# Block mask added on VectorE, the second layer's normalized input rebuilt in halves, and gate sums and residual selection moved, in a two-layer hybrid decoder kernel

**Profile.** One profiled execution on the slowest core, in us unless ns is written; L12 is line 12 of the kernel. 1 busy time (PEld: TensorE's weight loads), 2 busy tenths in 40 slices (PEclk: granted clock), 3 DMA queues, 4 the chain that ended last, 5 costly groups with the idle time before them and its releaser, 6 DMA issues.

```text
span 235.9 us, 3258 instructions; the slowest of 8 cores (226.7 to 235.9 us)
## 1 busy us (share of the span) xinstructions
PE 213.7 (91%) x1181; PEld 146.7 (62%) x1181; DVE 156.6 (66%) x309; ACT 111.2 (47%) x193; POOL 30.1 (13%) x60
## 2 busy tenths in 40 slices
PE   0199699999999999999799999998999699999993
PEld 0046377688886855888587788867687268534330
DVE  0339820987769966998996989998687589211202
ACT  2383302754571707585286854533473595512200
POOL 4499300200300000000000100001100000080000
PEclk9997769999999999999999999999998778888887
DMA  6999999999999999688982099369999999999001
GB/s 152 281 331 338 332 345 333 349 333 343 343 274 314 349 333 331 263 313 235 325 261 115 0 267 289 158 176 333 263 318 411 321 345 338 340 340 332 6 0 44
DMA packets 9551, 64.12 MB, mean 272 GB/s; under 512 B 1088, under 2 KB 1216, under 8 KB 2240
## 3 DMA queue, kind: packets, MB, share of 16 engines
q1 hardware_dynamic: 7920, 56.89, 72.5%
q10 hardware_dynamic: 1008, 4.94, 6.7%
q0 software_dynamic: 608, 2.10, 2.9%
HBM read 63.66 MB, written 0.26 MB: 271 GB/s over the span
## 4 chain that ended last, share of the span: by engine, by line
PE 81%; DMA 10%; DVE 3%; ACT 2%; SPq 2%; issue 1%; ACTq 0%; DVEq 0%
PE bank L585 47%; PE bank L612 11%; DMA raw<-ada_first 10%; PE bank L714 3%; PE bank L806 2%; PE bank L759 2%; PE bank L777 2%; PE bank L531 2%; PE bank L706 2%; PE bank L696 2%; SPq L397 1%; PE bank L548 1%; PE bank L762 1%; PE bank L625 1%; PE bank L796 1%
## 5 line engine op out<-in xcount | busy, mean ns | idle before, releaser
L1118 DVE TENSOR_TENSOR low<-raw,w_hi 128x1024 fp32r<-128x1024 f32 x40 | 47.3, 1228 | 4.5 <-ACT w_hi L852 4.4
L585 PE MATMUL bank<-w_hi,h_hi 128*128 128x512 f32 x120 | 50.0, 417 | 0.0
L585 PE MATMUL bank<-low,h_hi 128*128 128x512 f32 x120 | 47.9, 399 | 0.0
L585 PE MATMUL bank<-w_hi,h_lo 128*128 128x512 f32 x120 | 47.8, 398 | 0.0
L852 ACT ACTIVATE w_hi<-raw 128x1024 fp32r<-128x1024 f32 x40 | 39.9, 1056 | 7.0 <-PE bank L585 6.2
L585 PEld LDWEIGHTS bank<-w_hi,h_hi 128*128 128x128 f32 x120 | 23.3, 194 | 8.3 <-issue 3.8
L585 PEld LDWEIGHTS bank<-low,h_hi 128*128 128x128 f32 x120 | 23.2, 193 | 5.2
L585 PEld LDWEIGHTS bank<-w_hi,h_lo 128*128 128x128 f32 x120 | 23.4, 195 | 4.3
L1186 DVE SCALAR_TENSOR_TENSOR ada_row<-raw,c_pad,ada_row 128x512 f32<-128x512 f32 x28 | 19.4, 758 | 0.0
L852 ACT ACTIVATE ada_row<-bank 128x256 f32<-128x256 f32 (+1 forms) x12 | 5.4, 453 | 28.2 <-PE bank L531 16.1
L612 PE MATMUL bank<-raw,bx_kt 128*64 128x512 f32 x64 | 17.6, 700 | 0.2 <-ACT bx_kt L852 0.2
(11 more groups left out here) (251 smaller groups left out, 332.1 us busy)
## 6 DMA issues: line engine op xcount, KB each, us to landing
raw<-weights SPq DMA_DIRECT2D x28, 1024.0 KB, 15.7
raw<-ada SPq DMA_DIRECT2D x16, 1024.0 KB, 11.3
raw<-ada_first SPq DMA_DIRECT2D x8, 1024.0 KB, 22.2
act<-x_t SPq DMA_DIRECT2D x2, 1024.0 KB, 9.5
act<-weights ACTq DMA_DIRECT2D x1, 1024.0 KB, 7.1
act<-ln_gb POOLq DMA_DIRECT2D x2, 512.0 KB, 15.3
pt_a<-weights ACTq DMA_DIRECT2D x1, 1024.0 KB, 18.5
vals_probs<-weights ACTq DMA_DIRECT2D x1, 1024.0 KB, 11.4
```

Source lines behind the costliest of these rows:

```text
L585: last = pe.matmul(b[:, :], lhs, rhs, start=first and i == 0 and n == 0, stop=final and i == KH - 1 and n == 2)
L1118: return v_e.tensor_tensor(dst, whole, hi.bitcast(F32), ALU.subtract)
```

**Timings so far.**

| what | value |
|---|---|
| time, median of 2 runs | 237.52 us |
| profiled execution: time | 237.62 us |
| its span, slowest core (core 5) | 235.9 us |
| spans of the eight cores | 226.7 to 235.9 us |
| mean granted TensorE clock, cores 0, 1, 4, 5 | 0.926 to 0.932 |
| mean granted TensorE clock, cores 2, 3, 6, 7 | 0.966 to 0.977 |
| TensorE matmul busy | 213.7 us, 91% |
| VectorE busy | 156.6 us, 66% |
| ScalarE busy | 111.2 us, 47% |
| chain that ended last | TensorE 81%, DMA 10%, VectorE 3%, ScalarE 2% |

**Reference program.**

```python
def _rms_norm(x, g, eps=1e-6):
    xf = x.astype(jnp.float32)
    y = xf * lax.rsqrt(jnp.mean(xf * xf, axis=-1, keepdims=True) + eps)
    return (y * g.astype(jnp.float32)).astype(x.dtype)

# _moba, block-sparse causal attention, 8 heads of 64, after QK-norm
        l_sel = jnp.where(vmask[..., None], l_sel, NEG).reshape(b, h, MOBA_Q_CHUNK, topk * MOBA_BLOCK)
        l_own = jnp.einsum('bhqd,bhkd->bhqk', qc, k_own).astype(jnp.float32) * scale
        l_own = jnp.where(kpos[None, :] <= qpos[:, None], l_own, NEG)
        p = jax.nn.softmax(jnp.concatenate([l_sel, l_own], axis=-1), axis=-1).astype(v.dtype)
...
def _odd_mixer(h, w_in, w_out, ln_g, ln_b, ws, bs):
    u, v, z = jnp.split(h @ w_in, [C_WIDTH, 2 * C_WIDTH], axis=-1)
    u = jax.nn.gelu(u)
    v = (_layer_norm(jax.nn.gelu(v)) * ln_g + ln_b).astype(h.dtype)
...
    y = u * sg.reshape(b, s, C_WIDTH) * jax.nn.silu(z)
    return y @ w_out

def reference(x, c, ...):
    cs = jax.nn.silu(c)
    for layer in range(DEPTH):
        mod = cs @ ada_w[layer] + ada_b[layer]
        shift, scale, gate = jnp.split(mod, 3, axis=-1)
        h = _rms_norm(x, ln_g[layer]) * (1.0 + scale[:, None, :]) + shift[:, None, :]
        y = _even_mixer(h, ...) if layer % 2 == 0 else _odd_mixer(h, ...)
        x = x + gate[:, None, :] * y
    return x
```

**Modification.** The block mask is no longer added by TensorE (a bfloat16 matmul with an identity, for each head); VectorE adds it in the instruction that takes the row maximum. `ada` 6 moves behind `gemm` 15, next to `ada` 7. The squares of the second half of x1 are summed by VectorE. `xn1` is written in two halves, each with its transposes; VectorE writes all eight 128-column parts of `h1`, ScalarE copies each to its high part, and `gemm` 16 and 17 (`high_first`) make all high-by-high products first, then high by low weights, then the low part of `h1`. Job `split` 17 moves behind the second half, and `xsel` from behind the transposes to ahead of `gemm` 30.

```diff
--- before.py
+++ after.py
@@ -93,15 +93,15 @@
             ("adv", 4, 1, 0), ("mpv", 3), ("gemm", 11, 1), ("mnt",), ("p", 4), ("p", 5), ("adv", 4, 1, 1),
             ("ptr", 3), ("ptr", 4), ("ptr", 5), ("mnv",), ("mstat",), ("gemm", 11, 2), ("s", 6), ("s", 7),
             ("mnorm",), ("gemm", 11, 3), ("p", 6), ("early", 22), ("mod", 4), ("pv", 0), ("ptr", 6), ("p", 7),
-            ("hbt",), ("ptr", 7), ("y", 4, 8), ("pv", 1), ("early", 24), ("ada", 6), ("mod", 5), ("pv", 2),
+            ("hbt",), ("ptr", 7), ("y", 4, 8), ("pv", 1), ("early", 24), ("mod", 5), ("pv", 2),
             ("pv", 3), ("y", 0, 2), ("gemm", 12, 0), ("y", 2, 4), ("gemm", 13, 0), ("split", 14), ("split", 15),
-            ("split", 16), ("gemm", 14, 0), ("gemm", 15, 0), ("x1",), ("ada", 7), ("h1t", 0), ("split", 17),
-            ("h1t", 1), ("xsel",), ("gemm", 16, 0), ("early", 21), ("split", 18), ("split", 19), ("gemm", 17, 0),
+            ("split", 16), ("gemm", 14, 0), ("gemm", 15, 0), ("ada", 6), ("x1",), ("ada", 7), ("h1t", 0),
+            ("h1t", 1), ("split", 17), ("late",), ("gemm", 16, 0), ("early", 21), ("split", 18), ("split", 19), ("gemm", 17, 0),
             ("gemm", 18, 0), ("plain", 23), ("gemm", 19, 0), ("gemm", 20, 0), ("gemm", 21, 0), ("gemm", 22, 0),
             ("vnorm",), ("plain", 25), ("gemm", 23, 0), ("gemm", 24, 0), ("plain", 26), ("plain", 27),
             ("gemm", 25, 0), ("spat",), ("gemm", 26, 0), ("plain", 28), ("plain", 29), ("plain", 30),
             ("gemm", 27, 0), ("z1",), ("gate1",), ("z1t", 0), ("z1t", 1), ("plain", 31), ("gemm", 28, 0),
-            ("gemm", 29, 0), ("gemm", 30, 0), ("gemm", 31, 0)]
+            ("gemm", 29, 0), ("xsel",), ("gemm", 30, 0), ("gemm", 31, 0)]
 
 
 SCHED = plan()
@@ -162,7 +162,7 @@
             if job[0] in one:
                 engine = one[job[0]]
             else:
-                engine = ("act", "dve")[job[1] % 2] if job[0] == "ptr" else ("dve", "act")[job[1] % 2]
+                engine = ("act", "dve")[job[1] % 2] if job[0] == "ptr" else "h1"
             made.append((job, 4 + work % 4, engine))
             work += 1
     return made
...
@@ -316,7 +315,7 @@
         y_exact, y_hi_ready, y_ready = sem("y_exact"), sem("y_hi_ready"), sem("y_ready")
         x1_ready, ss1_ready, var1_ready, ln1_ready, xn1_ready = (sem("x1_ready"), sem("ss1_ready"), sem("var1_ready"),
                                                                  sem("ln1_ready"), sem("xn1_ready"))
-        h1_pair = sem("h1_pair")
+        h1_exact = sem("h1_exact")
         v_hat = sem("v_hat")
         h1_hi_ready, h1_ready, v_var, v_ln, v_ready = (sem("h1_hi_ready"), sem("h1_ready"), sem("v_var"), sem("v_ln"),
                                                        sem("v_ready"))
@@ -333,7 +332,10 @@
 
         def after_emptied(eng, label):
 
-            eng.wait_ge(emptied[EMPTIER[label]], EMPTY[label])
+            if EMPTIER[label] == "h1":
+                eng.wait_ge(h1_exact, 4 * label[1] + 4)
+            else:
+                eng.wait_ge(emptied[EMPTIER[label]], EMPTY[label])
 
         def fresh(pe, label):
 
...
@@ -567,6 +566,9 @@
                 tokens = slice(P * OWN, T) if layer == 0 and mat == "in" else slice(0, P)
                 if name in WHOLE:
                     tokens = slice(P * g, P * g + P)
+                if name == "cv0":
+                    high_first(w, b, hi, lo)
+                    return
                 for i in (i for a in parts for i in (2 * a, 2 * a + 1)):
                     k = KH * kh + i
                     if g == 0 and i % 2 == 0:
...
@@ -591,6 +591,27 @@
                 elif g == 3 or name not in WHOLE:
                     last.then_inc(part_done, 1)
 
+            def high_first(w, b, hi, lo):
+
+                for n in range(3):
+                    for i in range(KH):
+                        k = KH * HALVES[w][1] + i
+                        if n == 0:
+                            pe.wait_ge(w_hi_ready, 2 * w + i // 2 + 1)
+                            pe.wait_ge(h1_hi_ready, k + 1)
+                            lhs, rhs = h1_hi, hi
+                        elif n == 1:
+                            if i % 2 == 0:
+                                low_ready(pe, w, i // 2)
+                            lhs, rhs = h1_hi, lo
+                        else:
+                            if i % 2 == 0:
+                                pe.wait_ge(h1_ready, k // 2 + 1)
+                            lhs, rhs = h1_lo, hi
+                        last = pe.matmul(b[:, :], lhs[:, k, :], rhs[:, i, :], start=IS_FIRST[w] and n == 0 and i == 0,
+                                         stop=IS_LAST[w] and n == 2 and i == KH - 1)
+                last.then_inc(psum_ready if IS_LAST[w] else part_done, 1)
+
             def paired(w, b):
 
                 (name, _, _, _, _), kb = HALVES[w]
@@ -749,18 +770,13 @@
             def scores(h):
                 if h % 2:
                     return
-                pe.wait_ge(mask_ready, 1)
-                pe.wait_ge(consts, 3)
                 after_emptied(pe, ("qt",))
                 after_emptied(pe, ("kt", h // 2))
                 for e in range(2):
                     b = fresh(pe, ("s", h + e))
                     r = slice(DA * e, DA * e + DA)
-                    pe.matmul(b[:, :], qt[r, h // 2, :], kt[r, h // 2, :], start=True, stop=False,
-                              tile_position=(DA * e, 0))
-                for e in range(2):
-                    pe.matmul(bank(("s", h + e))[:, :], ident_bf[:, :], mask_bf[:, :, :].rearrange("p s q -> p (s q)"),
-                              start=False, stop=True).then_inc(psum_ready, 1)
+                    pe.matmul(b[:, :], qt[r, h // 2, :], kt[r, h // 2, :], start=True, stop=True,
+                              tile_position=(DA * e, 0)).then_inc(psum_ready, 1)
 
             def probs_turned(h):
                 pe.wait_ge(p_ready, h + 1)
@@ -782,7 +798,7 @@
             def h1_turned(half):
 
                 b = fresh(pe, ("h1t", half))
-                pe.wait_ge(xn1_ready, 1)
+                pe.wait_ge(xn1_ready, half + 1)
                 for q in range(4):
                     last = pe.transpose(b[:, P * q:P * q + P], xn1[:, CH * half + P * q:CH * half + P * q + P],
                                         col("turn", 0, P))
@@ -896,11 +912,10 @@
                 name = HALVES[w][0][0]
                 if not IS_LAST[w]:
                     return
-                if name in ("y0a", "y0b"):
-                    cc = int(name == "y0b")
-                    act_e.wait_ge(x1_ready, cc + 1)
-                    nc.scalar.activation(x1_sq[:, CH * cc:CH * cc + CH], xres[:, CH * cc:CH * cc + CH], ACT.Square,
-                                         accum_out=nrm[:, 0, cc:cc + 1]).then_inc(ss1_ready, 1)
+                if name == "y0a":
+                    act_e.wait_ge(x1_ready, 1)
+                    nc.scalar.activation(x1_sq[:, 0:CH], xres[:, 0:CH], ACT.Square,
+                                         accum_out=nrm[:, 0, 0:1]).then_inc(ss1_ready, 1)
                 if name in ON_DVE:
                     return
                 if name in ("bz", "cz"):
@@ -1062,23 +1077,9 @@
                 nc.scalar.preload_act_table_set("gelu_apprx_tanh_and_others")
 
             def h1_high(half):
-                ks = [slice(4 * half + 2 * n, 4 * half + 2 * n + 2) for n in range(2)]
-                if half:
-
-                    b = product(act_e, ("h1t", half))
-                    act_e.wait_ge(mod_ready, 6)
-                    for q in range(4):
-                        k = 4 * half + q
-                        ins = nc.scalar.activation(h1[:, k, :], b[:, P * q:P * q + P], ACT.Identity,
-                                                   bias=mod[:, 1, k:k + 1], scale=gain[:, 1, k:k + 1])
-                    ins.then_inc(emptied["act"], 1)
-                    after_emptied(act_e, ("h1t", half))
-                for n in range(2):
-                    if half == 0 and n == 0:
-                        act_e.wait_ge(h1_pair, 1)
-                    elif half == 0:
-                        after_emptied(act_e, ("h1t", half))
-                    copy(h1_hi[:, ks[n], :], h1[:, ks[n], :]).then_inc(h1_hi_ready, 1)
+                for k in range(4 * half, 4 * half + 4):
+                    act_e.wait_ge(h1_exact, k + 1)
+                    copy(h1_hi[:, k, :], h1[:, k, :]).then_inc(h1_hi_ready, 1)
 
             def v_rsqrt():
                 nc.scalar.preload_act_table_set(LNEXP)
@@ -1237,6 +1238,10 @@
                     after_emptied(dve, (name, 0))
                     dve.wait_ge(late_in, 16)
                     v_e.tensor_tensor(xres[:, cc], xres[:, cc], tmp[:, cc], ALU.add).then_inc(x1_ready, 1)
+                    if name == "y0b":
+                        dve.wait_ge(x1_ready, 2)
+                        v_e.tensor_tensor_reduce(out=x1_sq[:, cc], in0=xres[:, cc], in1=xres[:, cc], scale=1.0, scalar=0.0,
```

(51 more changed lines are left out.)

**Estimate beforehand.** TensorE was taken to set the pace, busy 61.24 of 62.00 us from 120 to 182 us, then the chain to h. Terms -1.8 - 1.85 - 0.7 + 1.0 = -3.35 us gave 234.2 us, range 232.2 to 236.6.

**Outcome.** The kernel needs nearly the same time, 0.4% less.

The changed kernel takes 236.17 us (median) against 237.11 us for the kernel before in the same rounds, a ratio of 0.996 with a 95% interval from 0.9941 to 0.998: 0.9 us faster, where 3.35 us were forecast. Ratios, and means over cores, use only executions in which neither half of the cores fell behind at a lower clock. The profiled execution of the changed kernel takes 235.74 us; its slowest core is now core 3 with a span of 234.0 us. All eight cores now show a mean granted clock of 0.919 to 0.937 in this execution. On a second chip, which grants its cores about 0.97, the same kernel ran at 1.0004 (0.9968 to 1.0039) of the kernel before: no difference.

What follows compares the result with a forecast made beforehand.

Steps and rivals of the forecast that it cites:

- the term for the gate sums: Ada 6, 1.85 us on the chain, moves behind gemm 15 into a wait of some 4.2 us; nearly all 1.85 won.
- The mask: Four pairs of mask products leave TensorE's path, about 2.2 us; VectorE's add gives back some 0.4, leaving 1.8 us won.
- The feared doubling of the instruction: Strongest counter-case: VectorE's add and maximum takes about twice 0.69 us, delaying splits and probabilities; kernel near 238.5 us, no faster.
- The chain to h: Second layer, before gemm 16: it starts near 188 instead of 190.08 us; split 17's delay returns most; 0.7 us won.
- The residual selection: Its 1.91 us leaves the place ahead of gemm 16; ahead of gemm 30, TensorE-bound, it costs about 1.0 us.

**Why the prediction missed most of its size.**

**The main cause.** The change was forecast to save 3.35 us and saved 0.9; its 236.17 us lie near the upper end of the range, 232.2 to 236.6. What failed is the term for the gate sums: half of the sums for the second layer's gate were moved behind gemm 15, into the wait for the normalized input, and "nearly all of the 1.85" us was to be won. The term counted what TensorE does and not whether the data is there. The DMA engines were already at a share of 1.00 from 165 to 203 us, at 327 to 342 GB/s, before the change. Work that starts 3 us sooner then meets loads that do not. With the moved sums put back to their old place the kernel ran at 0.9969 of the kernel before, the changed kernel at 0.996, so the move was worth 0.2 us, give or take 0.8.

The supply of loads is shown as the cause on chips that grant TensorE about 0.97 of its clock. On one of them the changed kernel gained nothing (ratio 1.0004), and the gate sums' products waited 0.8 to 2.3 us for their load on all eight cores. Leaving out two of the loads, 2 MB, ended these waits on every core and took 3.6 us from the kernel (0.985), and with those two loads left out the moved sums were worth 2.2 us (0.985 against 0.9944 with the sums back). On another such chip, with all loads in place and one of them issued later, the moved sums brought no gain (1.003 against 0.9984 with the sums back). On the chip granted 0.93, where the 0.9 us was measured, the same cause is likely but not shown, as the loads were not left out there. Its traces have the waits: with the selection of the residual rows moved into the wait before gemm 17, the sums' products waited 0.5 to 2.8 us on seven cores. In the changed kernel itself they waited on three cores, none of them the slowest, with the sums put back on none, and with only the mask changed, where the sums also stand at their old place, on one core, for 0.8 us.

**Why the slowest of eight cores hides it.** In the profiled execution of the changed kernel the slowest core, core 3, had no such wait of its products, and it shows most of the forecast. Against core 5, the slowest of the kernel before: 117.03 against 120.42 us from the 72 products near 50 us to gemm 12; 11.85 against 11.81 us for gemm 12 to 15; 14.35 against 14.61 us from there to gemm 18, and 36.32 against 35.26 us from gemm 18 to the last product. (Gemm 18 begins halfway through the 48 products of gemm 16 to 19 in the kernel before.) That sums to 2.55 us saved; 0.64 us of it was lost because core 3 began the 72 products that much later, so the spans are 234.0 and 235.9 us. The metric is the slowest of eight cores, though, and a wait for a load strikes a different core each time: in one execution of a variant a core that waited 2.79 us for the last gate load ended at 236.1 us, the seven others by 233.1. On the chip of 0.97 where the slowest core gained nothing, the mean span of all eight cores still fell from 229.1 us to 228.2, so the average core did gain.

**The mask: right.** Forecast 1.8 us, measured alone 1.5 us (ratio 0.9935). The products it removes took 2.2 us. The maximum with the mask takes 0.70 us, about as before, plus 0.14 us to read out, and VectorE, busy 20.6 of 22 us from 140 to 162 us where it was busy 20.0 before, is now what the slowest core's chain runs through. That the rest went there is likely and was not tested. The feared doubling of the instruction did not occur.

**The chain to h: mechanism right, size off.** The forecast said that the first product of gemm 16 comes 2 us earlier and that the split of block 17, moved behind the parts of h1, gives most of it back. Both are in the trace: 6.1 us instead of 8.0 from the end of gemm 15 to that product, then gemm 17 waits for its weights, so that gemm 16 and 17 take 8.2 us instead of 6.6, and gemm 18 begins only 0.25 us earlier in relation, not 0.7. With that split's work all but removed, on a chip granted 0.97, the kernel ran at 0.9958 of the kernel before, where the changed kernel on another such chip had 1.0004. That is about half of the 1.9 us of idle time and not clear of noise. The next blocks' weights had not landed: ScalarE of the slowest core waited 2.0 us for them.

**The residual selection: right.** Forecast at 1.0 us of cost in its late place. It takes 1.05 us there; placed between gemm 16 and 17, where TensorE idles anyway, the kernel was 1.0 us faster than the changed one (0.9917 against 0.996, but the intervals overlap, so this is not clear of noise).

**The sum again.** With these figures the terms are 1.5 for the mask, 0.2 for the gate sums, 0.25 for the chain to h and -1.0 for the selection, 0.95 us in all beside 0.9 measured. As the mask and the sums are known to 0.5 and 0.8 us only, that the total fits so closely is partly luck.

**Loads are one pool.** The Trainium skill, DMA: Bandwidth & Descriptors, section "Issuing engines are not separate DMA queues", says that transfers started from SyncE, ScalarE or GpSimd share the same DMA engines and interleave. The traces agree: with ScalarE's load of one late block issued at about 177 instead of 164 us, the products' wait for the gate load was gone on seven of eight cores, but ScalarE of all eight cores waited 0.7 to 4.9 us for weights that SyncE loads, with no gain (1.003).

**What to carry to other kernels.**

Before work is moved forward or into a gap, look at the DMA share of the same stretch: where it is at 1.00, the loads that the work needs set a second schedule, and a gain larger than their slack is not to be had by moving work. Follow each load from the moment when its slot comes free, since the order of jobs sets that too. And where the metric is the slowest core, read the waits of all cores, not only those of the slowest: a core that waits for nothing can be the slowest in one execution, and a waiting one in the next.

**What was not expected of the hardware.**

The granted clock has a level between full and half. In the profiled executions it falls to 0.81 of 2.4 GHz near 177 us on four cores of the kernel before and near 173 us on all eight of the changed one, and is still 0.81 from 190 to 222 us; the four other cores of the kernel before were at 1.00 from 190 to 222 us and ended 7 to 9 us before the slowest. It explains little of the result, since the slowest core was at 0.81 in both kernels, and its products of gemm 12 to 15, in which the fall comes, took 11.81 and 11.85 us. The Trainium skill, TensorE: Matmul & The Clock Gate, section "Seeing it yourself", describes a current limiter that takes a whole die to 13/16 once three of its cores multiply densely. The 0.81 agrees with that level. The extent does not: in the kernel before two cores of each die (0 and 1, 4 and 5) fell to it, and the two others stayed at 1.00. It also came only near 173 and 177 us, although TensorE had been busy for 58 or more of the 60 us from 60 to 120 us on all eight cores. Another chip kept all eight cores of the changed kernel at 1.00 in the same stretch, under the same products, so the level is not certain to come; the kernel before took 231.4 and 232.4 us (medians) on two such chips and 237.1 to 237.7 where it came.
